# Experts stage of a latent-attention and mixture-of-experts block: ScalarE's high halves of the next weights, one part ahead of VectorE's low halves

## The chip, the cores and the metric

The kernel runs on one core of one Trainium2 chip. The metric is device time in microseconds, of whole executions of the program. The kernel before took 2787.75 us in the median of three runs (2778.78 to 2788.71).

## What is computed

One layer of a backbone block over 2048 latent tokens of width 1024 with 256 context tokens in front: latent attention with 8 heads, then a hierarchical mixture of experts, then a final norm. The change lies in the experts. Each token goes to the best of 4 groups and to the best 2 of its 8 experts; tokens are sorted by expert, and each expert computes on its own tokens:

```python
def expert_block(args):
    xe, e = args
    return (jax.nn.silu(xe @ w_gate[e]) * (xe @ w_up[e])) @ w_down[e]
```

There are 32 experts; `w_gate` and `w_up` are 1024 x 512 each, `w_down` is 512 x 1024, all float32. The result is weighted by the router's gate and added to the stream. So each expert brings 6 MB of weights that are used once.

## The kernel before

The program has five stages one after the other: `project`, `attend`, `route`, `experts` and `combine`. `experts` works on blocks of 64 tokens; an expert has at least two blocks (`MIN_BLOCKS`) and more where the router sent it more tokens, 80 blocks in all here. The count and the first block of an expert are read at run time by each engine from a table (L1912, L1913). Experts are taken in pairs: `par` is 0 for the even one and 1 for the odd one, and the converted weights have two buffers by `par`.

A float32 weight w is used as two float16 numbers: high = float16(64 w) and low = 64 w - high. ScalarE makes the high half (`weights_hi`, L1838), VectorE the low half from the raw weight and the high half (`weights_lo`, L1843), and it waits for that high half. Each of the three weights of an expert is loaded and converted in two parts of 1 MB (parts 0 and 1 of gate, up, down), so that six parts of the next expert are converted while this one is computed. TensorE multiplies high by high, low by high and high by low rows.

The raw weights stand in `raw`: gate has two buffers (by `par`), up and down have one each. In the profile gate's buffer of even experts and up's buffer are both called `shared`; gate's buffer of odd experts is `gate_raw`. SP issues the loads in a fixed order (`refill`, L1953): gate of three experts ahead, up and down of two experts ahead, each when VectorE has made the low half of the expert that held the buffer (`w_ready`).

For a block j, TensorE does: the products with gate and up (`hidden`, L2152, 48 matmuls of 128 x 512 into `gu_ps`), the transposes of the rows of block j+1 (`rows_T`), the products with down of block j-1 (`products`, L2165), and the transpose of the hidden rows (`hidden_T`). Before an expert's first `hidden` it waits for all its gate and up halves (`w_ready`, L2184), and from its second block on for the down halves.

For a block, ScalarE (`blk`, L2060) does the Silu on `gu_ps` (L2064, `act_g`), the high half of the next rows (L2053, `xThi`), "early" conversions, the high half of the transposed hidden rows (L2069, `hidThi`), "late" conversions. VectorE (`blk`, L2106) does the multiply into `hid` (L2111), the copy of the low rows (L2092, `xTlo`), early conversions, the low half of the hidden rows (L2117, `hidTlo`), the weighted output of block j-1 (L2098, `y_out`), late conversions. Which parts are early and late in the first and second block of an expert is written out by hand in one table for both engines, `SPLITS` (L1948):

```python
SPLITS = (((("gate", 0),), (("gate", 1), ("up", 0))), ((("up", 1),), (("down", 0), ("down", 1))))
```

An expert's third and later blocks convert nothing. POOL gathers the rows of a block ahead and scatters the outputs with an addition to the stream in memory.

Of the kernel before, what the change touches and what calls it, by code (L numbers as in the profile page):

```python
# [41 lines left out]
EXPERTS = GROUPS_E * PER_GROUP  # L42
# [1775 lines left out]
def weight_slot(keep, n, par, part):  # L1818

    k = WEIGHT_SHAPES[n][0] // 2  # L1820
    return keep["raw"][n][par if n == "gate" else 0][:, part * k:(part + 1) * k, :]


def weight_halves(keep, n, par, part):

    k = WEIGHT_SHAPES[n][0] // 2
    return [t[:, par, part * k:(part + 1) * k, :] for t in keep["w"][n]]
# [10 lines left out]
def weights_hi(act, keep, n, e, par, part):  # L1838
    act.wait_ge(keep["w_in"][n, part, par if n == "gate" else 0], 8 * (e - par) + 16 if n == "gate" else 16 * e + 16)
    act.activation(weight_halves(keep, n, par, part)[0], weight_slot(keep, n, par, part), ACT.Copy, scale=WS).then_inc(keep["w_hi"][n], 1)  # L1840
# [9 lines left out]
def experts(nc, io, keep):  # L1850
# [6 lines left out]
    with ctx:  # L1857
# [47 lines left out]
        def over_experts(eng, first, body):  # L1905


            first()

            def one(e, par):  # L1910
                index = lambda o: tables[0:1, ds(o + e, 1)] if not isinstance(e, int) else tables[0:1, o + e:o + e + 1]
                count = eng.value_load(index(BLOCKS_OF), min_val=MIN_BLOCKS, max_val=PBLK)  # L1912
                start = 0 if isinstance(e, int) and e == 0 else eng.value_load(index(FIRST_OF), min_val=MIN_BLOCKS, max_val=LAST_BLOCK)  # L1913
                last = isinstance(e, int) and e == EXPERTS - 1
                body(e, par, count + ((start + count) & 1) if last else count, start, last)

            one(0, 0)
            one(1, 1)
            with eng.Fori(1, EXPERTS // 2 - 1) as ee:
                one(2 * ee, 0)  # L1920
                one(2 * ee + 1, 1)
            one(EXPERTS - 2, 0)
            one(EXPERTS - 1, 1)
# [17 lines left out]
        def ring(t, j):  # L1941

            return t[:, ds(j & 1, 1), :].rearrange("p a n -> p (a n)") if not isinstance(j, int) else t[:, j & 1, :]
# [1 line left out]
        def row_of_block(j, column):  # L1945
            return slots[:, ds(j, 1), column] if not isinstance(j, int) else slots[:, j:j + 1, column]

        SPLITS = (((("gate", 0),), (("gate", 1), ("up", 0))), ((("up", 1),), (("down", 0), ("down", 1))))  # L1948
        block = ctx.enter_context(nc.Block())

        @block.sync
        def _(sp):
            def refill(n, e, par, part):  # L1953

                wait_alone(sp, w_ready[n], 2 * (e - (2 if n == "gate" else 1)) + part + 1, sp_passed)
                load_weights(sp, io, keep, n, e, par, part)

            sp.wait_ge(xe_in, 16)

            for n, e in (("up", 1), ("gate", 2), ("down", 1)):  # L1960
                for part in range(2):
                    refill(n, e, e % 2, part)
            with sp.Fori(0, EXPERTS // 2 - 2) as i:
                for par in range(2):
                    e = 2 * i + par
                    for n, ahead in (("gate", 3), ("up", 2), ("down", 2)):
                        for part in range(2):
                            refill(n, e + ahead, (par + ahead) % 2, part)
            for e in range(EXPERTS - 4, EXPERTS - 2):
                for n, ahead in (("gate", 3), ("up", 2), ("down", 2)):  # L1970
                    for part in range(2):
                        if e + ahead < EXPERTS:
                            refill(n, e + ahead, (e + ahead) % 2, part)
# [73 lines left out]
        @block.scalar  # L2047
        def _(act):
            act.preload_act_table(ACT.Silu)

            def rows_hi(j):
                act.wait_ge(x_full, j + 1)
                act.activation(xT[0][:, :, :], x_ps[0][:, :].rearrange("p (k t) -> p k t", k=DC), ACT.Copy).then_inc(x_hi, 1)  # L2053

            def first():
                rows_hi(0)
                for part in range(2):
                    weights_hi(act, keep, "down", 0, 0, part)

            def blk(j, split, early=(), late=()):  # L2060
                act.wait_ge(g_full, j + 1)
                if not (isinstance(j, int) and j == 0):
                    act.wait_ge(hid_ready, j)
                act.activation(act_g[:, :], gu_ps[:, 0:HALF_FF], ACT.Silu, scale=1 / WS).then_inc(act_ready, 1)  # L2064
                rows_hi(j + 1)
                for n, part in early:
                    split(n, part)
                act.wait_ge(h_full, j + 1)
                act.activation(hidT[0][:, :, :], h_ps[:, 0:HALF_FF].rearrange("p (k t) -> p k t", k=FC), ACT.Copy).then_inc(h_hi, 1)  # L2069
                for n, part in late:  # L2070
                    split(n, part)

            def body(e, par, count, start, last):
                split = lambda n, part: weights_hi(act, keep, n, e + 1, 1 - par, part)
                for i, (early, late) in enumerate(SPLITS):
                    blk(start + i, split, *((), ()) if last else (early, late))
                with act.If(count > MIN_BLOCKS):
                    with act.Fori(MIN_BLOCKS, count) as k:
                        blk(start + k, split)

            over_experts(act, first, body)

        @block.vector
        def _(dve):
            for signal in (y_ready, y_free):
                dve.sem_inc(signal, 1)
            dve.memset(xe[:, :, :], 0.0).then_inc(xe_clear, 1)
            dve.tensor_copy(ident16[:, :], ident[:, :]).then_inc(ident_ready, 1)

            def rows_lo(j):  # L2090
                dve.wait_ge(x_full, j + 1)
                dve.tensor_copy(xT[1][:, :, :], x_ps[1][:, :].rearrange("p (k t) -> p k t", k=DC)).then_inc(x_lo, 1)  # L2092

            def outputs(j):
                dve.wait_ge(y_full, j + 1)
                dve.wait_ge(y_free, j + 1)
                gate = slots[:, :, :].bitcast(F32)[:, ds(j, 1), GATE] if not isinstance(j, int) else slots[:, :, :].bitcast(F32)[:, j:j + 1, GATE]
                dve.scalar_tensor_tensor(out=ring(y_out, j), in0=y_ps[:, :], scalar=gate, in1=g2b[:, :],  # L2098
                                         op0=ALU.mult, op1=ALU.mult).then_inc(y_ready, 1)

            def first():
                rows_lo(0)
                for part in range(2):
                    weights_lo(dve, keep, "down", 0, 0, part)

            def blk(j, split, early=(), late=()):  # L2106
                zeroth = isinstance(j, int) and j == 0
                dve.wait_ge(act_ready, j + 1)
                if not zeroth:
                    dve.wait_ge(h_full, j)  # L2110
                dve.scalar_tensor_tensor(out=hid[:, :], in0=gu_ps[:, HALF_FF:FF], scalar=1 / WS, in1=act_g[:, :],  # L2111
                                         op0=ALU.mult, op1=ALU.mult).then_inc(hid_ready, 1)
                rows_lo(j + 1)
                for n, part in early:
                    split(n, part)
                dve.wait_ge(h_hi, j + 1)
                dve.tensor_tensor(hidT[1][:, :, :], h_ps[:, 0:HALF_FF].rearrange("p (k t) -> p k t", k=FC), hidT[0][:, :, :],  # L2117
                                  ALU.subtract).then_inc(h_ready, 1)
                if not zeroth:
                    outputs(j - 1)  # L2120
                for n, part in late:
                    split(n, part)

            def body(e, par, count, start, last):
                split = lambda n, part: weights_lo(dve, keep, n, e + 1, 1 - par, part)
                for i, (early, late) in enumerate(SPLITS):
                    blk(start + i, split, *((), ()) if last else (early, late))
                with dve.If(count > MIN_BLOCKS):
                    with dve.Fori(MIN_BLOCKS, count) as k:
                        blk(start + k, split)  # L2130
                if last:
                    outputs(start + count - 1)

            over_experts(dve, first, body)

        @block.tensor
# [229 lines left out]
```

## Time and profile before

| | us |
|---|---|
| median of 3 runs | 2787.75 |
| lowest, highest | 2778.78, 2788.71 |
| the profiled execution's own time | 2786.7 |
| its span, first to last instruction | 2785.1 |
| TensorE busy (share of the span) | 2478.9 (89%) |
| VectorE busy | 1634.5 (59%) |
| ScalarE busy | 1466.0 (53%) |
| GpSimd busy | 1108.1 (40%) |

The profiled execution takes 1.6 us more than its span, for what lies around the first and the last instruction. Engines are PE (TensorE; PEld is its weight load), DVE (VectorE), ACT (ScalarE), POOL (GpSimd) and SP. A row of the waits or of a timeline names the instruction that stood idle and, behind the arrow, what ended its wait; "issue" is time in which an engine waited for nothing that the profile shows.

### The profile page before, as it was taken

What the parts mean: (1) busy time and instruction counts of PE and PEld (TensorE: products, weight loads), DVE (VectorE), ACT (ScalarE), POOL (GpSimd) and SP (SyncE); (2) the same over time, 40 slices, a digit from 0 to 9 for tenths busy, and PEclk for the clock granted to TensorE, in tenths of its full rate; (3) what the DMA queues carried; (4) which work ended last, traced back from release to release, by engine and by line L of the source; (5) the groups of instructions that cost most, each with busy time, mean ns of one, the idle gap of its engine ahead of it and who ended that gap; (6) DMA issues with size and microseconds to landing.
All of it is one profiled execution on the core that took longest, in us unless ns stands there. A gap on an engine that the chain in (4) does not pass through costs nothing. (4 is left out here: it accounts for less than half of the span.)

```text
span 2785.1 us, 56277 instructions
## 1 busy us (share of the span) xinstructions
PE 2478.9 (89%) x18693; PEld 1474.6 (53%) x18694; DVE 1634.5 (59%) x2879; ACT 1466.0 (53%) x2197; POOL 1108.1 (40%) x737
## 2 busy tenths in 40 slices
PE   6888889999999999999999969992899999999991
PEld 2455446666665666666666635552454555455440
DVE  3566645454545545454545534655787777876773
ACT  3566555565665656564655612332666555655653
POOL 0000026354554535454554500112455655655551
PEclk9999999999999999999999989995999999999996
DMA  7222138586785858586775863334999899998967
GB/s 262 91 91 91 45 74 163 105 158 127 139 160 111 154 96 164 101 159 121 138 147 107 161 204 125 121 122 157 347 326 343 258 286 310 327 312 242 312 188 267
DMA packets 767095, 502.17 MB, mean 180 GB/s; under 512 B 622482, under 2 KB 640570, under 8 KB 766992
## 3 DMA queue, kind: packets, MB, share of 16 engines
q1 hardware_dynamic: 742544, 458.17, 60.7%
q0 software_dynamic: 24496, 43.30, 7.3%
q8 instruction: 30, 0.49, 0.1%
q14 instruction: 25, 0.20, 0.0%
HBM read 303.82 MB, written 56.74 MB: 129 GB/s over the span
## 5 line engine op out<-in xcount | busy, mean ns | idle before, releaser
L874 POOL TENSOR_TENSOR attend_split<-attend_prob,attend_split 128x1024 f16<-128x1024 f32 (+1 forms) x256 | 601.4, 2369 | 602.8 <-ACT attend_split L932 602.8
L925 ACT ACTIVATE attend_prob<-attend_s_ps,attend_neg_max 128x1024 f32<-128x1024 f32 (+1 forms) x384 | 343.2, 897 | 412.3 <-DVE attend_neg_max L1025 412.3
L1019 DVE TENSOR_REDUCE attend_mx<-attend_s_ps 128x1 f32<-128x512 f32 (+1 forms) x640 | 393.3, 635 | 130.4 <-PE attend_s_ps L1140 116.2
L1152 PE MATMUL attend_o_ps<-attend_v,attend_pT 128*128 128x256 f16 x2304 | 399.3, 275 | 22.8 <-DMA attend_pT<-attend_split 19.1
L1154 PE MATMUL attend_o_ps<-attend_v,attend_pT 128*128 128x128 f16 x2304 | 391.9, 220 | 0.0
L932 ACT ACTIVATE attend_split<-attend_prob 128x1024 f16<-128x1024 f32 (+1 forms) x256 | 297.2, 1161 | 4.2
L2160 PE MATMUL experts_gu_ps<-gate_up_hi,experts_xThi 128*64 128x512 f16 x1280 | 257.2, 388 | 46.2 <-DVE gate_up_lo L1846 33.2
L1994 POOL DMA_INDIRECT x<-experts_y_out,experts_target x80 | 194.1, 2427 | 155.6 <-DVE experts_y_out L2098 118.4
L2160 PE MATMUL experts_gu_ps<-gate_up_lo,experts_xThi 128*64 128x512 f16 x1280 | 256.0, 386 | 0.0
L1152 PEld LDWEIGHTS attend_o_ps<-attend_v,attend_pT 128*128 128x128 f16 x2304 | 226.7, 98 | 55.3 <-DMA attend_pT<-attend_split 18.1
L2160 PE MATMUL experts_gu_ps<-gate_up_hi,experts_xTlo 128*64 128x512 f16 x1280 | 255.9, 385 | 0.0
L1136 PE MATMUL attend_s_ps<-attend_kThi,attend_qThi 128*128 128x512 f16 (+1 forms) x640 | 231.1, 361 | 13.0 <-ACT attend_prob L925 11.9
L1846 DVE SCALAR_TENSOR_TENSOR gate_up_lo<-shared,gate_up_hi 128x2048 f16<-128x2048 f32 x96 | 218.6, 2290 | 39.9 <-ACT gate_up_hi L1840 39.9
L1137 PE MATMUL attend_s_ps<-attend_kTlo,attend_qThi 128*128 128x512 f16 (+1 forms) x640 | 230.5, 360 | 0.0
L1138 PE MATMUL attend_s_ps<-attend_kThi,attend_qTlo 128*128 128x512 f16 (+1 forms) x640 | 230.2, 360 | 0.0
L1139 PE MATMUL attend_s_ps<-krT_hi,qrT 128*128 128x512 f16 (+1 forms) x640 | 230.1, 360 | 0.0
L1140 PE MATMUL attend_s_ps<-krT_lo,qrT 128*128 128x512 f16 (+1 forms) x640 | 230.0, 359 | 0.0
L1154 PEld LDWEIGHTS attend_o_ps<-attend_v,attend_pT 128*128 128x128 f16 x2304 | 226.9, 98 | 2.1
L1039 DVE TENSOR_SCALAR attend_o_out<-attend_o_ps,attend_inv 128x128 f32<-128x128 f32 x128 | 44.9, 351 | 280.6 <-PE attend_o_ps L1154 280.6
L1989 POOL DMA_INDIRECT experts_xe<-h,experts_source x83 | 152.3, 1834 | 102.8 <-issue 64.0
L1840 ACT ACTIVATE gate_up_hi<-shared 128x2048 f16<-128x2048 f32 x96 | 181.1, 1902 | 18.3 <-DMA shared<-in_w_gate 16.7
L2064 ACT ACTIVATE experts_act_g<-experts_gu_ps 128x256 f32<-128x256 f32 x80 | 30.7, 384 | 224.0 <-PE experts_gu_ps L2160 224.0
(284 smaller groups left out, 4767.6 us busy)
## 6 DMA issues: line engine op xcount, KB each, us to landing
shared<-in_w_up SPq DMA_DIRECT2D x64, 1024.0 KB, 7.8
down_raw<-in_w_down SPq DMA_DIRECT2D x64, 1024.0 KB, 9.2
shared<-in_w_gate SPq DMA_DIRECT2D x32, 1024.0 KB, 6.2
gate_raw<-in_w_gate SPq DMA_DIRECT2D x32, 1024.0 KB, 6.1
shared<-in_mod_w SPq DMA_DIRECT2D x8, 2048.0 KB, 8.1
project_x_t<-in_xc SPq DMA_DIRECT2D x9, 1024.0 KB, 8.6
attn<-attend_o_out SPq DMA_DIRECT2D x128, 64.0 KB, 1.6
gate_up_hi<-attn SPq DMA_DIRECT2D x16, 512.0 KB, 3.9
```

The costliest lines, as they stand in the source:

```text
L874: pool.tensor_tensor(split[part][par][:, 1, :], prob[:, cols[part][0]:cols[part][1]], split[part][par][:, 0, :], ALU.subtract).then_inc(lo ...
L925: act.activation(prob[:, k0:k1], row[:, k0:k1], ACT.Exp, bias=neg_max[:, 1:2], scale=SOFTMAX_SCALE, accum_out=rsum[:, n:n + 1]).then_inc(s ...
L932: act.activation(split[part][par][:, 0, :], prob[:, cols[part][0]:cols[part][1]], ACT.Copy).then_inc(hi_ready[part], 1)
L1019: step.did(dve.tensor_reduce(mx[:, c:c + 1], s_ps[:, c, 0:SB[c][1]], AX.X, ALU.max))
L1136: pe.matmul(out, qT[0][:, q], kT[0][:, keys], start=True, stop=False)
L1137: pe.matmul(out, qT[0][:, q], kT[1][:, keys], start=False, stop=False)
L1138: pe.matmul(out, qT[1][:, q], kT[0][:, keys], start=False, stop=False)
L1139: pe.matmul(out, r, krT[0][:, keys], start=False, stop=False)
L1140: pe.matmul(out, r, krT[1][:, keys], start=False, stop=True).then_inc(s_full, 1)
L1152: pe.matmul(o_ps[:, 0:2 * VD], pT[part][par][:, j, :], v[:, key, :, :].rearrange("p a n -> p (a n)"), start=(key == 0), stop=False)
L1154: ins = pe.matmul(o_ps[:, 0:VD], pT[part][par][:, n + j, :], v[:, key, 0, :], start=False, stop=(key == KT - 1))
L2160: ins = pe.matmul(gu_ps[lanes[h], :], xT[rows][:, c, :], keep["gate_up"][low][:, par, k, :, h * HALF_FF:(h + 1) * HALF_FF], start=(c == 0 ...
```

## The change

ScalarE and VectorE get a table each. VectorE's (`SPLITS_LO`) is the old one. ScalarE's (`SPLITS_HI`) is the same sequence moved forward by one part: gate 1, up 0, up 1 in the first block, down 0, down 1 in the second. Gate part 0 of the expert after next is converted behind all blocks of an expert, and for expert 1 ahead of the stage's first block.

```diff
-        SPLITS = (((("gate", 0),), (("gate", 1), ("up", 0))), ((("up", 1),), (("down", 0), ("down", 1))))
+        SPLITS_HI = (((("gate", 1),), (("up", 0), ("up", 1))), ((("down", 0),), (("down", 1),)))
+        SPLITS_LO = (((("gate", 0),), (("gate", 1), ("up", 0))), ((("up", 1),), (("down", 0), ("down", 1))))
...
                 rows_hi(0)
                 for part in range(2):
                     weights_hi(act, keep, "down", 0, 0, part)
+                weights_hi(act, keep, "gate", 1, 1, 0)
...
                 split = lambda n, part: weights_hi(act, keep, n, e + 1, 1 - par, part)
-                for i, (early, late) in enumerate(SPLITS):
+                for i, (early, late) in enumerate(SPLITS_HI):
                     blk(start + i, split, *((), ()) if last else (early, late))
                 with act.If(count > MIN_BLOCKS):
                     with act.Fori(MIN_BLOCKS, count) as k:
                         blk(start + k, split)
+                if not (isinstance(e, int) and e >= EXPERTS - 2):
+                    weights_hi(act, keep, "gate", e + 2, par, 0)
...
                 split = lambda n, part: weights_lo(dve, keep, n, e + 1, 1 - par, part)
-                for i, (early, late) in enumerate(SPLITS):
+                for i, (early, late) in enumerate(SPLITS_LO):
                     blk(start + i, split, *((), ()) if last else (early, late))
```

ScalarE's queue in the two blocks of an even expert, from behind the first Silu, before (the conversions are those of the odd expert that follows; `shared` is up's raw buffer here):

```order
L2053 ACTIVATE experts_xThi<-experts_x_pshi 128x512
L1840 ACTIVATE gate_up_hi<-gate_raw 128x4x512
L2069 ACTIVATE experts_hidThi<-experts_h_ps 128x256
L1840 ACTIVATE gate_up_hi<-gate_raw 128x4x512
L1840 ACTIVATE gate_up_hi<-shared 128x4x512
L2064 ACTIVATE experts_act_g<-experts_gu_ps 128x256
L2052 REGISTER_ALU
L2053 ACTIVATE experts_xThi<-experts_x_pshi 128x512
L1840 ACTIVATE gate_up_hi<-shared 128x4x512
L2069 ACTIVATE experts_hidThi<-experts_h_ps 128x256
L1840 ACTIVATE experts_down_hi<-down_raw 128x2048 x2
```

and now:

```order
L2056 ACTIVATE experts_xThi<-experts_x_pshi 128x512
L1840 ACTIVATE gate_up_hi<-gate_raw 128x4x512
L2073 ACTIVATE experts_hidThi<-experts_h_ps 128x256
L1840 ACTIVATE gate_up_hi<-shared 128x4x512 x2
L2068 ACTIVATE experts_act_g<-experts_gu_ps 128x256
L2055 REGISTER_ALU
L2056 ACTIVATE experts_xThi<-experts_x_pshi 128x512
L1840 ACTIVATE experts_down_hi<-down_raw 128x2048
L2073 ACTIVATE experts_hidThi<-experts_h_ps 128x256
L1840 ACTIVATE experts_down_hi<-down_raw 128x2048
```

The first block has both parts of up behind gate part 1, and the second has one part of down ahead of `hidThi` and one behind it. Gate part 0 has left the first block. It stands at the end of the expert before, behind the loop over further blocks (L2081, L2082) and ahead of the register loads for the next expert; here at the end of an odd expert, for the odd expert after next:

```order
L2082 REGISTER_ALU
L2082 COMPARE_AND_BRANCH
L2081 UNCONDITIONAL_BRANCH
L1840 ACTIVATE gate_up_hi<-gate_raw 128x4x512
L1919 REGISTER_ALU
L1919 COMPARE_AND_BRANCH
```

Nothing moved on VectorE, TensorE, POOL or SP.

## Rows read from the trace of the kernel before


**Rows 1.** Windows, the experts' stage: busy time, clock granted, DMA share, GB/s.
```profile
1950.00:2728.00 778.00, 726.81 (x6536) 387.72 (x6533) 579.66 (x507) 446.60 (x428) 443.78 (x404) 0.98 0.91 292
```

**Rows 2.** Waits of the experts' stage: us in total, times, longest us.
```profile
DVE gate_up_lo L1846 <- ACT gate_up_hi L1840: 59.1, 62, 1.7
...
PE experts_gu_ps L2160 <- DVE gate_up_lo L1846: 33.2, 17, 2.1
...
PE experts_gu_ps L2160 <- issue: 11.9, 13, 1.2
```

**Rows 3.** Timeline of ACT, a two-block expert: start us, us, instruction, idle before.
```profile
2069.48 0.38 ACT L2064 ACTIVATE experts_act_g<-experts_gu_ps 128x256 f32<-128x256 f32 x1 [3.42 <-PE experts_gu_ps L2160]
...
2070.53 1.90 ACT L1840 ACTIVATE gate_up_hi<-shared 128x2048 f16<-128x2048 f32 x1
2073.11 0.38 ACT L2069 ACTIVATE experts_hidThi<-experts_h_ps 128x256 f16<-128x256 f32 x1 [0.68 <-PE experts_h_ps L2149]
2073.40 3.70 ACT L1840 ACTIVATE gate_up_hi<-shared 128x2048 f16<-128x2048 f32 x2
2078.42 0.39 ACT L2064 ACTIVATE experts_act_g<-experts_gu_ps 128x256 f32<-128x256 f32 x1 [1.32 <-PE experts_gu_ps L2160]
...
2079.46 1.90 ACT L1840 ACTIVATE gate_up_hi<-shared 128x2048 f16<-128x2048 f32 x1
...
2082.33 3.70 ACT L1840 ACTIVATE experts_down_hi<-down_raw 128x2048 f16<-128x2048 f32 x2
2089.45 0.38 ACT L2064 ACTIVATE experts_act_g<-experts_gu_ps 128x256 f32<-128x256 f32 x1 [3.42 <-PE experts_gu_ps L2160]
```

**Rows 4.** Timeline of DVE, the same expert.
```profile
2069.90 0.42 DVE L2111 SCALAR_TENSOR_TENSOR experts_hid<-experts_gu_ps,experts_act_g 128x256 f32<-128x256 f32 x1 [0.78 <-ACT experts_act_g L2064]
2070.24 0.68 DVE L2092 CAST experts_xTlo<-experts_x_pslo 128x512 f16<-128x512 f32 x1
2072.47 2.29 DVE L1846 SCALAR_TENSOR_TENSOR gate_up_lo<-shared,gate_up_hi 128x2048 f16<-128x2048 f32 x1 [1.54 <-ACT gate_up_hi L1840]
2074.68 0.42 DVE L2117 TENSOR_TENSOR experts_hidTlo<-experts_h_ps,experts_hidThi 128x256 f16<-128x256 f32 x1
2075.01 0.74 DVE L2098 SCALAR_TENSOR_TENSOR experts_y_out<-experts_ye_ps,experts_slots,g2b 128x512 f32 x1
2075.67 4.49 DVE L1846 SCALAR_TENSOR_TENSOR gate_up_lo<-shared,gate_up_hi 128x2048 f16<-128x2048 f32 x2
2080.07 0.42 DVE L2111 SCALAR_TENSOR_TENSOR experts_hid<-experts_gu_ps,experts_act_g 128x256 f32<-128x256 f32 x1
2080.40 0.68 DVE L2092 CAST experts_xTlo<-experts_x_pslo 128x512 f16<-128x512 f32 x1
2081.40 2.29 DVE L1846 SCALAR_TENSOR_TENSOR gate_up_lo<-shared,gate_up_hi 128x2048 f16<-128x2048 f32 x1 [0.32 <-ACT gate_up_hi L1840]
...
2084.60 4.49 DVE L1846 SCALAR_TENSOR_TENSOR experts_down_lo<-down_raw,experts_down_hi 128x2048 f16<-128x2048 f32 x2
```

**Rows 5.** Timeline of PE, two borders that wait for VectorE.
```profile
1972.76 0.41 PE L2160 MATMUL experts_gu_ps<-gate_up_hi,experts_xThi 128*64 128x512 f16 x2 [0.57 <-DVE gate_up_lo L1846]
...
2084.04 0.41 PE L2160 MATMUL experts_gu_ps<-gate_up_hi,experts_xThi 128*64 128x512 f16 x2 [2.03 <-DVE gate_up_lo L1846]
```

**Rows 6.** Windows, the first and the last half-clock stretch behind a long gap.
```profile
1994.47:1997.88 3.41, 3.41 (x17) 1.69 (x19) 3.41 (x3) 1.90 (x2) 0.15 (x2) 0.50 1.05 345
...
2697.62:2701.03 3.41, 3.33 (x16) 1.69 (x18) 3.41 (x4) 2.07 (x2) 2.42 (x2) 0.50 0.23 67
```

**Rows 7.** Windows in two-block experts: 20 us, and 2 us within it.
```profile
2078.00:2098.00 20.00, 17.97 (x168) 9.75 (x164) 17.36 (x15) 13.53 (x12) 11.92 (x11) 1.00 1.03 348
...
2089.00:2091.00 2.00, 2.00 (x23) 1.05 (x21) 1.11 (x3) 1.38 (x3) 0.58 (x3) 1.00 1.03 396
```

**Rows 8.** Loads of down and up in the stage, from issue to landing.
```profile
DMA to landing us min/median/max: 7.2/9.2/13.9
...
shared<-in_w_up SPq DMA_DIRECT2D x60, 1024.0 KB, 7.8
```

## The prediction

> **What bounds the kernel now.** I read first where the time of the experts' stage lies, since the change touches only that stage. It is 778.0 us of the 2785.1 us span, and TensorE is busy in 726.8 of them [rows 1]: the stage is bound by TensorE except for gaps before the first matmul of an expert. The view of waits says what ends those gaps [rows 2]: VectorE's low halves (`gate_up_lo`) 33.2 us in 17 waits, and "issue", TensorE's own sequencer, 11.9 us in 13 waits, or 0.92 us each. The reader should see that these are two kinds of border between experts. One of the 17 is a short one of 0.57 us at the start of the stage [rows 5]; the other 16 are (33.2 - 0.57) / 16 = 2.04 us each, as the one of 2.03 us shown [rows 5]. They follow experts of two blocks. The 13 follow experts with more blocks, where the low halves have long been done and TensorE still needs 0.92 us to leave its loop and load the next expert's block count and start.
>
> Then I read one two-block expert on ScalarE [rows 3] and on VectorE [rows 4]. Call S0 the start of the Silu of its first block (2069.48) and S1 that of its second (2078.42, 8.94 later). The next expert's Silu comes 11.03 after S1, so the border costs 11.03 - 8.94 = 2.09 us. TensorE waits for the low half of up, part 1, which VectorE starts at 2081.40, S1+2.98. VectorE is late for two reasons: it stood idle 1.54 us before the low half of gate, part 0 (the high half came from ScalarE only just before), and 0.32 us before the low half of up, part 1 [rows 4]. All such waits of VectorE on ScalarE are 59.1 us in 62 waits, two for each of the 31 conversions [rows 2].
>
> **The change, step by step.** It removes and adds no conversion; ScalarE does every high half one part earlier in the same sequence, and gate part 0 of the expert after next at the end of an expert. VectorE's order is as before.
>
> VectorE, with durations and spacings from [rows 4]. The multiply into `hid` starts at S0+0.42, the cast `xTlo` at S0+0.76, and it frees the engine 0.68 later (spacing of 2080.40 and the idle start at 2081.40 - 0.32). Low gate part 0 now starts at once, S0+1.44, and ends at S0+3.7. `hidTlo` needs ScalarE's `hidThi`, which starts at S0+3.63 for 0.38 [rows 3]: S0+4.05 instead of S0+5.20, so 1.15 is gained and 0.4 of the 1.54 becomes a wait for `hidThi`. Output, low gate 1 and low up 0 take 0.33 + 0.66 + 4.40 from there: S0+9.44, or S1+0.50 for the second `hid` (before: 2080.07, S1+1.65). Then 0.33 + 0.68, with the high half there already: low up 1 starts at S1+1.51 instead of S1+2.98, 1.47 us earlier.
>
> TensorE would be released 1.47 us earlier, which leaves 2.03 - 1.47 = 0.56 us of the gap. But the 0.92 us of its sequencer runs in the same gap, and after two-block experts it has the same branch and the same two register loads to make. **What is late next is the sequencer.** So each of the 16 gaps falls from 2.04 to 0.92: 1.12 x 16 = **17.9 us**. The bounds are 0.56 (VectorE alone decides, 1.48 x 16 = 23.7 us) and 1.2, the longest issue wait (0.84 x 16 = 13.4 us); I take the mean of the nearest rows, the 13 borders that have no wait for VectorE. The short one of 0.57 us I count at nothing, as it is under the 0.92 already.
>
> The clock. Directly behind five of the 16 long gaps TensorE's granted clock is at the lower level, 1.2 instead of 2.4 GHz, for 3.41 us; the first and last of the five are shown [rows 6]. What TensorE did before each fall was to stand idle for 2.03 to 2.1 us. Each costs half its length, 1.7 us, in all 8.5. Behind none of the 13 issue gaps does the clock fall. When the long gaps become such gaps, I take it that the five falls go: **8.5 us**; bounds 0 and 8.5.
>
> ScalarE. Per two-block expert it makes the same six conversions. At the end of an expert it now runs one more before the next Silu: high down 1 starts at S1+3.91, 1.80 a piece, so high gate 0 ends near S1+7.6; the next Silu is due at S1+9.9. It is covered by 2.2 us. If that cover were gone, each us would be a us of the path. Before `hidThi` stands one conversion as before, now down part 0 in the second block.
>
> The loads. A high half taken earlier needs its load earlier, and the up and down buffers are single: a load starts when the low half is done. For down part 0 the time between was from 2084.60 + 2.29 (end of the first of the two) to the next expert's high half at 2082.33 + 19.97: 15.4 us. Now the low half ends at S1+7.4, and the high half runs in front of `hidThi` at S1+18.8+1.04: 12.4 us. Down part 1 has from S1+9.6 to S1+22.7, 13.1 us, up part 1 from S1+3.8 to S1+15.6, 11.8 us. Landings take 9.2 us for down and 7.8 for up in the median, 13.9 at most for down [rows 8]. So 3 to 4 us of slack are left where there were 6 to 8. The traffic also grows: in 20 us of such experts the DMA moved 348 GB/s with its engines wholly busy, 6.96 MB per expert [rows 7]; at a period of 18.9 us that is 368 GB/s. A stretch of 2 us shows 396 GB/s [rows 7], so I hold it to be possible, with later landings in the longest runs of two-block experts. I put 1 us for that; bounds 0 and the whole 17.9.
>
> The Trainium skill (DMA: Bandwidth & Descriptors, "Where 436 GB/s comes from") states that for transfers between HBM and SBUF the HBM side binds at about 358 GB/s per core. By it 6.96 MB need 19.4 us and the period could not fall to 18.9; the gain of the gaps would be 8.5 us instead of 17.9. The trace's 396 GB/s over 2 us does not agree, though its mean of 348 over 20 us does.
>
> SP's issues come at the same places in its queue, earlier in time. POOL's gathers and scatters follow TensorE's and VectorE's progress and keep their order. Sum: 17.9 + 8.5 - 1.0 = 25.4 us off the profiled execution's own 2786.7, which gives 2761.3. That execution stands 1 us under the median of the runs, so I predict **2761 us**.
>
> **Rivals.**
> Clock unchanged: the five falls of the clock come with the work of these experts and not with the gap. Against it: all five stand right behind a long gap. For it: eleven long gaps have none, so a fall is no sure mark of a gap. Time: 2786.7 - 17.9 = 2769.
> The loads bound it: if the 348 GB/s of [rows 7] were the rate that the DMA can keep up, the period stays at 20 us, ScalarE waits for landings and the gaps stay: 2787; with a rate between, about 358 GB/s, 16 x 0.53 = 8.5 us go: 2778. Against it: the slack of 3 us pays for an excess of 0.5 to 1.1 us an expert over three to six of them, and 13 of the 29 borders in [rows 2] (17 - 1 and 13) belong to longer experts, whose further blocks convert nothing and let the queue drain.
> Slower: high down part 0 waits for its load in front of `hidThi`, and behind it on ScalarE stand `hidThi` and down part 1; VectorE's `hidTlo`, output and both low halves of down follow. VectorE works some 17.3 of the 18.9 us, so 1.6 us of delay are absorbed; the loss begins when landings pass 12.4 + 1.6 = 14.0 us and passes the gain at 15.1. At 16.5 us it would be 1.4 x 16 = 22 us slower, 2809. Now they take 9.2, and the longest is 13.9 [rows 8].
> The change does not do what it says: the high halves are earlier but VectorE, or a late Silu behind the added high gate 0, still ends the gaps; 2787.
>
> **How the numbers follow.** Forecast 0.68; clock unchanged 0.14; loads 0.12; slower 0.04; no effect 0.02. About 0.5%, 14 us or 2774, is what a measurement of this kernel can tell from no change. Faster by more: the first two, less 0.04 for a small gain at both bounds (13.4 us without the clock), 0.78. Slower: 0.04 and 0.01 of the loads, 0.05. The rest, 0.17, is within. The forecast's own bounds are 2786.7 - 23.7 - 8.5 = 2754.5 and, with the clock, 2769. The range goes from 2753 to 2779, which takes in the loads' partial case and leaves out its full one, the slower one and no effect.
>
> **What would show it.** VectorE's waits on ScalarE's high halves fall from 59.1 us to nearly nothing. TensorE's waits for `gate_up_lo` fall from 17 to a few, and its issue waits rise from 13 to about 29, near 0.9 us each. Silu to Silu over a border is 9.9 instead of 11.03. TensorE's clock in the stage after 1990 us has no stretch at the lower level. The stage is 26 us shorter. I am wrong if ScalarE shows waits for DMA before its high halves of some us in sum, if down landings pass 12 us, or if gaps of 2 us remain.

## The result and the profile after

| | before | after |
|---|---|---|
| median, us | 2787.72 (4 runs) | 2739.56 (4 runs) |
| lowest, highest | 2778.78, 2788.71 | 2739.33, 2748.12 |
| the profiled execution's own time | 2786.7 | 2739.33 |
| first Silu of the experts' stage | 1956.9 | 1949.8 |
| last Silu | 2722.6 | 2675.4 |
| between them | 765.7 | 725.6 |

The ratio to the kernel before is 0.9839, 95% interval 0.9822 to 0.9856. Two more measurements of the same kernel gave 0.9862 (0.9841 to 0.9882) and 0.9846 (0.9831 to 0.9861). The profiled executions differ by 47.4 us. Of these 40.1 lie between the stage's first and last Silu, and 7.1 lie ahead of the stage, where the code is the same.

The experts' stage in the view of windows [rows 1]:

```profile
1943.00:2681.00 738.00, 719.84 (x6538) 379.90 (x6536) 583.62 (x507) 447.20 (x428) 462.48 (x404) 0.99 0.95 308
```

It is 738 us instead of 778, with TensorE idle for 18 us instead of 51. The waits in it (waiting instruction, what ended the wait, us in total, times, longest), beside [rows 2]:

```profile
DVE experts_hidTlo L2123 <- ACT experts_hidThi L2073: 63.6, 76, 2.6
...
PE experts_gu_ps L2166 <- DVE gate_up_lo L1846: 11.7, 16, 2.2
...
ACT gate_up_hi L1840 <- DMA shared<-in_w_up: 5.6, 5, 1.9
ACT experts_down_hi L1840 <- DMA down_raw<-in_w_down: 3.2, 4, 1.1
...
PE experts_gu_ps L2166 <- issue: 0.8, 4, 0.4
```

VectorE's 62 waits for high halves of gate and up are gone. Its waits for `hidThi` grow from 19 with 30.0 us in all to 76 with 63.6 us. These cost nothing where VectorE is ahead, but the 0.41 us in the first block of a two-block expert are followed by no idle time of VectorE up to low up 1, so they are part of the 0.62 us that TensorE still waits. TensorE's waits for `gate_up_lo` are still 16, but take 11.7 us instead of 33.2. And its issue waits, 11.9 us in 13 before, are all but gone. ScalarE now waits 8.8 us for landings, where it had no such wait.

A two-block expert on ScalarE (start us, us, instruction, idle before), beside [rows 3]; S0 is 2057.82 and S1 2066.76:

```profile
2057.82 0.38 ACT L2068 ACTIVATE experts_act_g<-experts_gu_ps 128x256 f32<-128x256 f32 x1 [2.01 <-PE experts_gu_ps L2166]
...
2061.45 0.38 ACT L2073 ACTIVATE experts_hidThi<-experts_h_ps 128x256 f16<-128x256 f32 x1 [0.68 <-PE experts_h_ps L2155]
2061.73 3.70 ACT L1840 ACTIVATE gate_up_hi<-shared 128x2048 f16<-128x2048 f32 x2
2066.76 0.38 ACT L2068 ACTIVATE experts_act_g<-experts_gu_ps 128x256 f32<-128x256 f32 x1 [1.32 <-PE experts_gu_ps L2166]
...
2067.80 1.90 ACT L1840 ACTIVATE experts_down_hi<-down_raw 128x2048 f16<-128x2048 f32 x1
...
2070.67 1.90 ACT L1840 ACTIVATE experts_down_hi<-down_raw 128x2048 f16<-128x2048 f32 x1
2072.47 1.90 ACT L1840 ACTIVATE gate_up_hi<-gate_raw 128x2048 f16<-128x2048 f32 x1
2076.37 0.38 ACT L2068 ACTIVATE experts_act_g<-experts_gu_ps 128x256 f32<-128x256 f32 x1 [2.01 <-PE experts_gu_ps L2166]
```

High down 0 (S1+1.04), `hidThi`, high down 1 (S1+3.91) and high gate 0 (S1+5.71) come where the prediction has them, and the next Silu is at S1+9.61, where it was S1+11.03 before and S1+9.9 in the prediction. The same expert on VectorE, beside [rows 4]:

```profile
2058.24 0.42 DVE L2117 SCALAR_TENSOR_TENSOR experts_hid<-experts_gu_ps,experts_act_g 128x256 f32<-128x256 f32 x1 [0.45 <-ACT experts_act_g L2068]
...
2059.18 2.28 DVE L1846 SCALAR_TENSOR_TENSOR gate_up_lo<-shared,gate_up_hi 128x2048 f16<-128x2048 f32 x1
2061.87 0.42 DVE L2123 TENSOR_TENSOR experts_hidTlo<-experts_h_ps,experts_hidThi 128x256 f16<-128x256 f32 x1 [0.41 <-ACT experts_hidThi L2073]
2062.34 0.75 DVE L2104 SCALAR_TENSOR_TENSOR experts_y_out<-experts_ye_ps,experts_slots,g2b 128x512 f32 x1
...
2067.40 0.42 DVE L2117 SCALAR_TENSOR_TENSOR experts_hid<-experts_gu_ps,experts_act_g 128x256 f32<-128x256 f32 x1
2067.74 0.68 DVE L2098 CAST experts_xTlo<-experts_x_pslo 128x512 f16<-128x512 f32 x1
2068.34 2.28 DVE L1846 SCALAR_TENSOR_TENSOR gate_up_lo<-shared,gate_up_hi 128x2048 f16<-128x2048 f32 x1
```

Low gate 0 starts at once, `hidTlo` waits 0.41 us for `hidThi`, `hid` of the second block is at S1+0.64 and low up 1 at S1+1.58 without a wait.

The loads after, down and then up, beside [rows 8]:

```profile
DMA to landing us min/median/max: 7.4/10.7/17.1
...
shared<-in_w_up SPq DMA_DIRECT2D x60, 1024.0 KB, 10.0
```

The landings are later: 10.7 us in the median for down where it was 9.2, 17.1 at most where it was 13.9, and 10.0 for up where it was 7.8. Two periods of the longest run of two-block experts, and its last one, in the view of windows (the last two numbers are DMA share and GB/s), beside [rows 7]:

```profile
2057.80:2094.90 37.10, 35.86 (x330) 19.47 (x331) 34.94 (x28) 27.05 (x24) 25.27 (x21) 1.00 1.06 353
...
2113.50:2132.00 18.50, 18.50 (x174) 9.59 (x174) 17.04 (x14) 12.30 (x13) 12.89 (x11) 1.00 1.06 359
```

### The profile page after: what moved, and what is told of

The parts are those of the page before. It is cut to its first block and busy times, and to the rows that moved or that the text cites. A ratio compares the mean times of both kernels' runs of the same rounds, so it can differ in the third digit from the quotient of the medians.

```text
span 2737.7 us, 56277 instructions
## 1 busy us (share of the span) xinstructions
PE 2463.8 (90%) x18693; PEld 1463.4 (53%) x18694; DVE 1638.0 (60%) x2879; ACT 1466.5 (54%) x2197; POOL 1126.7 (41%) x737
## 5 line engine op out<-in xcount | busy, mean ns | idle before, releaser
L2166 PE MATMUL experts_gu_ps<-gate_up_hi,experts_xThi 128*64 128x512 f16 x1280 | 252.4, 384 | 13.7 <-DVE gate_up_lo L1846 11.7
L1992 POOL DMA_INDIRECT experts_xe<-h,experts_source x83 | 161.1, 1941 | 96.0 <-issue 67.2
L1373 POOL DMA_INDIRECT slots<-route_tok,route_r_dest_i x32 | 33.0, 1033 | 276.4 <-DVE route_r_dest_i L1762 267.6
```

Source lines behind the costliest of these rows:

```text
L2166: ins = pe.matmul(gu_ps[lanes[h], :], xT[rows][:, c, :], keep["gate_up"][low][:, par, k, :, h * HALF_FF:(h + 1) * HALF_FF], start=(c == 0 ...
```

## Why the issue waits went

The forecast left the issue waits behind longer experts in place. These rows show what they hung on. First the last block of a three-block expert before: VectorE's low half of down and `hid`,

```profile
2148.38 2.29 DVE L1846 SCALAR_TENSOR_TENSOR experts_down_lo<-down_raw,experts_down_hi 128x2048 f16<-128x2048 f32 x1
2150.58 0.42 DVE L2111 SCALAR_TENSOR_TENSOR experts_hid<-experts_gu_ps,experts_act_g 128x256 f32<-128x256 f32 x1
```

then the first register load of TensorE's sequencer for the next expert (the view of line L1912 in 2150.0 to 2153.5; min/median/max, then first and last start),

```profile
L1912 PEldq TENSOR_LOAD <-tables x1: 450/450/450, 2151.4 to 2151.4; - x1
```

and TensorE's last transposes and the next expert's first matmul:

```profile
2152.09 0.44 PE L2149 MATMUL experts_h_ps<-ident,experts_hid 128*128 128x128 f32 x2
2153.36 0.41 PE L2160 MATMUL experts_gu_ps<-gate_up_hi,experts_xThi 128*64 128x512 f16 x2 [0.83 <-issue]
```

The load starts at 2151.4, 0.4 us after `hid` ended at 2151.00. The matmul starts 2.36 us after that end, 0.83 us after TensorE's own work was done. TensorE's transposes of `hid` came only at 2152.09, so `hid` was in time for the array, but its sequencer had stood at the wait for `hid` (in `hidden_T`) and could take up the next expert's loads only then. `hid` was late, at 2150.58, since VectorE was still at the low halves of down. The same place behind a three-block expert after the change:

```profile
2185.98 0.42 DVE L2117 SCALAR_TENSOR_TENSOR experts_hid<-experts_gu_ps,experts_act_g 128x256 f32<-128x256 f32 x1
```

```profile
L1912 PEldq TENSOR_LOAD <-tables x1: 363/363/363, 2186.8 to 2186.8; - x1
```

```profile
2188.57 0.44 PE L2155 MATMUL experts_h_ps<-ident,experts_hid 128*128 128x128 f32 x2
2188.93 0.41 PE L2166 MATMUL experts_gu_ps<-gate_up_hi,experts_xThi 128*64 128x512 f16 x2
```

`hid` starts 0.57 us after the Silu instead of 1.65 us after it, the load starts at 2186.8, and the matmul follows the transposes at 2188.93, 0.36 us after they start and with no wait. So both kinds of gap, the one that names VectorE and the one that names "issue", had the same cause: VectorE's delay.

The trace of the kernel before held a test of this. Fourteen experts have more than two blocks, and only 13 have an issue wait behind them. The fourteenth is the one expert of four blocks. By its last block VectorE has caught up, and `hid` starts 0.41 us after the Silu (2501.33):

```profile
2501.74 0.43 DVE L2111 SCALAR_TENSOR_TENSOR experts_hid<-experts_gu_ps,experts_act_g 128x256 f32<-128x256 f32 x1 [4.09 <-ACT experts_act_g L2064]
```

Behind it TensorE makes the same branch and the same two register loads, the next Silu comes 8.93 us later, and there is no gap.

## The experiments

The theory, A: VectorE's schedule decides both kinds of gap, and falls of TensorE's clock follow gaps of 2 us. The rivals: B, the issue gaps belong to the sequencer alone; C, the parts of the change add up; D, the loads bound the changed kernel; E, the falls of the clock are not bound to the gaps. Here is what all the kernels gave. The numbers are worked out from the starts of the 80 Silus of each profile: the border is the median time from the last Silu of an expert to the first of the next, 8.93 us where TensorE has no gap, and falls are stretches of TensorE's clock at 1.2 GHz behind these 28 borders.

| kernel | first Silu | first to last | border, 15 two-block experts | border, 13 longer | falls |
|---|---|---|---|---|---|
| before | 1956.9 | 765.7 | 11.03 | 9.85 | 4 |
| after | 1949.8 | 725.6 | 9.62 | 8.93 | 0 |
| e1_after_again | 1958.9 | 725.4 | 9.62 | 8.93 | 0 |
| e9_after_5 | 1961.5 | 723.3 | 9.62 | 8.93 | 0 |
| e2_gate0_only | 1962.8 | 768.0 | 11.09 | 9.86 | 5 |
| e3_rest_only | 1960.3 | 747.2 | 10.24 | 9.40 | 0 |
| e4_late_hid | 1959.5 | 757.3 | 9.62 | 10.71 | 3 |
| e5_late_hid_half | 1965.1 | 737.2 | 9.66 | 9.69 | 0 |
| e6_both_ahead | 1956.6 | 723.1 | 9.09 | 8.93 | 0 |
| e10_both_5 | 1957.4 | 724.7 | 9.09 | 8.93 | 1 |
| e7_after_half_loads | 1962.5 | 718.2 | 9.62 | 8.98 | 0 |
| e8_both_half_loads | 1956.9 | 712.8 | 9.14 | 8.93 | 0 |
| e11_late_up1 | 1950.8 | 803.4 | 13.39 | 10.56 | 12 |

The first two experts are outside the two columns, since they wait for their first rows, and so is the expert of four blocks: its border is 8.93 or 8.94 us in every kernel but e4 (10.53) and e5 (9.52). A column is a median, and where most of its borders hold a fall, as the 13.39 of e11 does, the fall's 1.7 us are in it. Another fall stands behind the border after the second expert in most profiles, those of before and after among them.

**The changed kernel again**, no edit, twice:

> The changed kernel once more, to see how much of the 47 us lies ahead of the experts' stage. If the 7 us by which the profiled execution was early at the stage's first Silu are not from the change, the first Silu here is anywhere between 1945 and 1960 us, and the stage from first to last Silu is again 725 to 727 us. If they are from the change, the first Silu is again near 1950, and the kernel before run beside it near 1957 each time.

> The changed kernel beside e10 on the same chip: a ratio to the kernel before of 0.984 to 0.988.

The medians of e1 and e9 were 2749.6 and 2747.46 us beside 2787.35 and 2789.76 for the kernel before. The first Silu lies between 1950 and 1962 us with the same kernel, and the stage takes 723 to 726 us each time. So the 7.1 us ahead of the stage are not the change's, and its gain is 40 us; the first ratio owes part of its size to them.

**Gate part 0 ahead alone:**

```diff
-        SPLITS_HI = (((("gate", 1),), (("up", 0), ("up", 1))), ((("down", 0),), (("down", 1),)))
+        SPLITS_HI = (((), (("gate", 1), ("up", 0))), ((("up", 1),), (("down", 0), ("down", 1))))
```

> Only gate part 0 is converted ahead; the other high halves stay where they were. Theory A (VectorE's schedule decides, and the two waits are in series): VectorE no longer waits 1.54 us before low gate 0, but then waits for high gate 1 (ends S0+5.8) and for high up 1 (ends S1+2.94), so low up 1 starts at S1+2.98 as before, TensorE's 16 gaps stay at 2.0 us and the issue gaps at 0.9 us: the stage stays at 765 us, the time within 3 us of the kernel before. Rival C (the parts of the change add up): 16 x 1.15 = 18 us or more are gained here.

The time was 2787.99 us, ratio 1.0005 (0.9993 to 1.0017). The waits:

```profile
DVE gate_up_lo L1846 <- ACT gate_up_hi L1840: 38.1, 61, 1.7
PE experts_gu_ps L2166 <- DVE gate_up_lo L1846: 33.4, 17, 2.1
...
PE experts_gu_ps L2166 <- issue: 12.3, 13, 1.4
```

This piece of the change alone brings nothing. VectorE's waits for high halves fall from 59.1 to 38.1 us, but TensorE's two rows are those of before: the 1.54 us are given back in later waits, 0.41 us for `hidThi`, 0.58 ahead of low gate 1 and 0.64 ahead of low up 1, which starts only with its high half as before. C falls.

**The rest without gate part 0:**

```diff
-        SPLITS_HI = (((("gate", 1),), (("up", 0), ("up", 1))), ((("down", 0),), (("down", 1),)))
+        SPLITS_HI = (((("gate", 0),), (("gate", 1), ("up", 0), ("up", 1))), ((("down", 0),), (("down", 1),)))
...
-                weights_hi(act, keep, "gate", 1, 1, 0)
...
-                if not (isinstance(e, int) and e >= EXPERTS - 2):
-                    weights_hi(act, keep, "gate", e + 2, par, 0)
```

> Gate part 0 stays in the first block; up and down go one part ahead. Theory A: only the 0.32 us wait before low up 1 goes, low up 1 starts at S1+2.66, the 16 gaps fall from 2.04 to 1.7 us (5 us) and the issue gaps behind longer experts by the same 0.32 (4 us): the stage is 756 us, 9 us less, plus or minus 2 us for falls of the clock. Rival B (the issue gaps belong to TensorE's sequencer alone): only 5 us are gained, issue waits stay 13 at 0.92 us. Rival C (parts add up to the whole with e2): about 22 us.

The time was 2770.55 us, ratio 0.9935 (0.9916 to 0.9954), 17 us less where 9 were expected.

```profile
PE experts_gu_ps L2163 <- DVE gate_up_lo L1846: 27.0, 16, 2.7
...
PE experts_gu_ps L2163 <- issue: 6.5, 13, 1.0
```

TensorE's gap at a two-block border is 1.62 us where 1.7 was expected, and the issue waits are half of before, as A has it and B has not. What the expectation missed is the clock: with gaps of 1.62 us none of the four falls behind these borders is left, 4 x 1.7 = 6.8 us. The border column of e3 flatters it: with one conversion more in the first block ScalarE gives the second block's Silu 0.37 us late (9.31 us behind the first instead of 8.94), and the border is counted from there. Per two-block expert 0.42 us are gained, 6.2 us in all, and with 5.4 us behind the longer experts and the clock's 6.8 this gives the stage's 18.5. 17 and 0 make less than the whole change's 38 (e1, on the same chip), so the two parts need each other.

**`hid` late, in blocks where TensorE has time for it** (`delay` is true in the loop over an expert's third and later blocks; `idle` is a buffer of its own, 128 x 2048 and in the second kernel 128 x 1024):

```diff
+                if delay:
+                    dve.memset(idle[:, :], 0.0)
                 dve.scalar_tensor_tensor(out=hid[:, :], in0=gu_ps[:, HALF_FF:FF], scalar=1 / WS, in1=act_g[:, :],
```

> The changed kernel with one VectorE memset of 128x2048 (some 1.8 us) ahead of the multiply into hid in the third and later blocks of an expert. TensorE does not need that hid for another 2.7 us. Theory A (TensorE's sequencer stands at the wait of hidden_T until hid is there, and only then reaches the register loads): hid is 1.8 us later than in the changed kernel, 0.6 later than in the kernel before, so the issue gaps behind the 13 longer experts come back at 1.3 to 1.6 us, 17 to 20 us in all, and the 16 gaps behind two-block experts stay at 0.62. Rival B (the issue gaps do not depend on hid): they stay away, Silu to Silu over these borders is 8.93 as in the changed kernel.

> As e4 with a memset of half the size, 128x1024, some 0.9 us. Theory A: the issue gap is what is left of (end of hid, then 2.4 us for the sequencer's branch and register loads, 2.7 with the pair loop's branch) after TensorE's own work, which ends at S+3.6 in the last block. With hid ending at S+1.8 that is 0.6 to 0.9 us behind each of the 13 longer experts, some 10 us in all beside the changed kernel, and the same as before the change. Rival B: 8.93 from Silu to Silu, no gap.

Waits of e4, then of e5:

```profile
PE experts_gu_ps L2169 <- issue: 25.4, 14, 2.2
...
PE experts_gu_ps L2169 <- DVE gate_up_lo L1846: 12.8, 16, 2.6
```

```profile
PE experts_gu_ps L2169 <- DVE gate_up_lo L1846: 12.7, 16, 2.4
...
PE experts_gu_ps L2169 <- issue: 11.0, 14, 1.1
```

The issue waits are back: 25.4 us in e4 and 11.0 in e5, where the changed kernel has 0.8. The borders behind longer experts are 10.71 and 9.69, 1.78 and 0.76 us over 8.93; for e5 that is in the range of A, for e4 it is 0.2 over it. The single gaps of e4 are 1.69 to 1.75 us in nine cases and 2.12 to 2.15 in four. The borders behind two-block experts stay at 9.62 and 9.66. Each ran once (2780.82 and 2766.23 us), with 32 and 12 us more from first to last Silu than the changed kernel. B falls: VectorE's `hid` sets the issue gaps. In e4 three of the 13 have a fall of the clock behind them, two of the four long ones and one of 1.75 us.

**Half the load.** In the stage each load moves the first half of its rows (the refill calls `load_weights` with `part_of` 2). The other half of the raw buffer keeps older weights, so e7 and e8 show times and not the block's result:

```diff
+    m = k // part_of
...
-    v = (v[ds(e, 1)] if not isinstance(e, int) else v[e:e + 1])[:, :, part * k:(part + 1) * k, :]
-    sp.dma_start(weight_slot(keep, n, par, part), v.rearrange("a p k n -> p (a k) n")).then_inc(
+    v = (v[ds(e, 1)] if not isinstance(e, int) else v[e:e + 1])[:, :, part * k:part * k + m, :]
+    sp.dma_start(weight_slot(keep, n, par, part)[:, 0:m, :], v.rearrange("a p k n -> p (a k) n")).then_inc(
```

> The changed kernel with loads of half the size in the experts' stage (each part loads only the first half of its rows; the rest of the raw buffer keeps older weights). Theory A: ScalarE's waits for landings (8.6 us) are gone, but the borders stay at 9.62, because VectorE ends them; the stage shrinks by no more than 1 us, plus up to 3 us in the first five blocks. Rival D (the loads bound the changed kernel): the borders shrink and the stage by 5 us or more.

Landings of down in e7:

```profile
DMA to landing us min/median/max: 3.4/3.7/5.1
```

Landings fall from 10.7 to 3.7 us and the borders stay at 9.62. From the fifth Silu on the stage takes 682.3 us, in the changed kernel 681.8. All of ScalarE's 8.8 us of waits for landings lie in that stretch, and they cost nothing there; D falls. The first five blocks were 8 us shorter (35.8 instead of 43.8), more than the 3 expected: at the start of the stage loads do bind.

**High halves two parts ahead, low halves one** (the additions in `first` are left out):

```diff
-        SPLITS_HI = (((("gate", 1),), (("up", 0), ("up", 1))), ((("down", 0),), (("down", 1),)))
-        SPLITS_LO = (((("gate", 0),), (("gate", 1), ("up", 0))), ((("up", 1),), (("down", 0), ("down", 1))))
+        SPLITS_HI = (((("up", 0),), (("up", 1), ("down", 0))), ((("down", 1),), ()))
+        SPLITS_LO = (((("gate", 1),), (("up", 0), ("up", 1))), ((("down", 0),), (("down", 1),)))
...
                 if not (isinstance(e, int) and e >= EXPERTS - 2):
-                    weights_hi(act, keep, "gate", e + 2, par, 0)
+                    for part in range(2):
+                        weights_hi(act, keep, "gate", e + 2, par, part)
...
+                if not (isinstance(e, int) and e >= EXPERTS - 2):
+                    weights_lo(dve, keep, "gate", e + 2, par, 0)
```

> The high halves two parts ahead of the old order and the low halves one part ahead: low gate 0 of the expert after next ends an expert, low up 1 falls into the first block. Theory A: VectorE no longer ends TensorE's gaps behind two-block experts. If only VectorE bounds them, 16 x 0.69 = 11 us are gained beside the changed kernel. If the loads bound a period of 17.9 us (6.96 MB in it are 389 GB/s, where 348 was the mean before), ScalarE waits for landings by tens of us in sum and the gain is under 5 us or negative. I expect the second in the longest runs of two-block experts and the first in single ones: 4 to 8 us gained.

> e6 again. Its stage was 2.3 us shorter than the changed kernel's in one profile each; if that is all, the ratio lies about 0.001 under that of e9 and their intervals overlap, for the loads take back most of what the 16 gaps of 0.62 us give.

> e6 with loads of half the size, as in e7. Theory A: with both causes gone, no gap over 0.2 us is left behind two-block experts, Silu to Silu is 8.9 to 9.0 everywhere, and the stage is 11 us shorter than in e7. Whatever e6 falls short of this is the price of the loads.

e6 took 2746.51 us, ratio 0.9858 (0.9838 to 0.9879), beside e1's 0.9862. e10 took 2745.93 us, ratio 0.9839 (0.9821 to 0.9857), beside 0.9846 of e9. So it is the same time as the changed kernel's within the measurement, though the borders fell from 9.62 to 9.09. The waits of e10, and its longest run of two-block experts in the view of windows:

```profile
ACT experts_down_hi L1840 <- DMA down_raw<-in_w_down: 18.6, 12, 4.7
...
ACT gate_up_hi L1840 <- DMA shared<-in_w_up: 10.5, 8, 3.1
...
PE experts_gu_ps L2171 <- issue: 4.0, 5, 2.1
```

```profile
2060.00:2114.00 54.00, 51.86 (x478) 27.54 (x474) 48.25 (x39) 36.95 (x34) 39.84 (x31) 1.00 1.06 356
```

ScalarE waits 29 us for landings. Behind three of them in a row its Silu is late, and TensorE stands 2.44 us for `hid` and then 2.12 us at "issue". Between the two the clock falls, for 6.83 us; this is the one fall of e10 in the table:

```profile
2114.38 0.44 PE L2160 MATMUL experts_h_ps<-ident,experts_hid 128*128 128x128 f32 x2 [2.44 <-DVE experts_hid L2120]
2116.94 0.64 PE L2171 MATMUL experts_gu_ps<-gate_up_hi,experts_xThi 128*64 128x512 f16 x2 [2.12 <-issue]
```

```profile
2115.02:2121.85 6.83, 4.91 (x24) 2.53 (x26) 6.83 (x5) 5.00 (x4) 2.80 (x2) 0.50 1.07 353
```

And in the run of 54 us the DMA moves 356 GB/s, with its engines busy all the time. With half the load (e8) the stage from the fifth Silu on takes 674.4 us, 8 us less than e7; with the whole load e6 takes 679.0 and e10 681.5. So of those 8 us the loads take back 5 to 7. e8 missed its own number too: 5.4 us under e7 over the whole stage instead of 11, since VectorE waits 0.59 us for ScalarE's high gate 0 at the end of 13 experts (its two-block borders are 9.14 and not 8.94), and its start was 2.6 us slower.

**A long gap put back.** The memset of 128 x 2048 ahead of low up 1 in the second block of every expert:

```diff
                 rows_lo(j + 1)
+                if delay:
+                    dve.memset(idle[:, :], 0.0)
                 for n, part in early:
```

> The changed kernel with a memset of 1.76 us on VectorE ahead of low up 1 in each expert's second block. The 16 gaps behind two-block experts grow from 0.62 to about 2.3 us. Theory A on the clock (falls of the granted clock follow gaps of 2 us and more, and their going is part of the gain): some 4 to 8 falls come back behind these gaps, 1.7 us each. Rival E (the falls belong to some executions, not to the gaps): none or one after the first five blocks, as in the changed kernel. Theory A on the sequencer: the low halves of down and with them hid in a third block come 1.7 us later, less VectorE's slack of 0.4, so the issue gaps behind longer experts come back at 1 to 1.5 us.

It took 2817.88 us, in one run. One such gap with VectorE's memset ahead of it, and the stretch behind it in the view of windows (the third number from the end is the granted clock, as a share of 2.4 GHz):

```profile
2102.49 1.76 DVE L2122 MEMSET experts_idle<- 128x2048 f32 x1 [0.38 <-issue]
2106.74 0.41 PE L2169 MATMUL experts_gu_ps<-gate_up_hi,experts_xThi 128*64 128x512 f16 x2 [2.85 <-DVE gate_up_lo L1846]
```

```profile
2108.00:2111.40 3.40, 3.40 (x19) 1.88 (x16) 3.40 (x2) 0.00 (x0) 3.08 (x2) 0.51 1.01 377
```

The gaps came out at 2.7 to 3.1 us, more than the 2.3 expected, for VectorE stands 0.38 us at "issue" ahead of the memset, which the expectation left out: 0.62 + 0.38 + 1.7 = 2.7. There are 12 falls, 11 of them behind the 15 gaps at two-block borders; 4 to 8 were expected. The issue gaps behind the 13 longer experts are back at 1.5 to 1.9 us, and behind the expert of four blocks, where VectorE catches up, there is again none. Taken together, over the borders of the table: gaps of up to 1.4 us, no fall in any profile; 1.5 to 1.9 us, 2 falls in 37 (none behind the 15 of 1.62 us in e3, one of the nine in e4, one of the 13 in e11); 2.0 to 2.2 us, 11 in 35 (4 and 5 of 15 in before and e2, two of four in e4, none behind one in e6; e10's fall came ahead of its gap); 2.7 to 3.1 us, 11 in 15. E falls.

## Why the prediction was wrong

The forecast was 2761 us, with a range of 2753 to 2779; 2739.56 was measured. It had the sign and the engine, and its sum was too small: 25.4 us, where the stage gave 40.1 and the profiled execution another 7.1 that is not the change's.

- **VectorE's schedule** held. Low up 1 was expected at S1+1.51 and came at S1+1.58; the gap that VectorE leaves was expected at 0.56 us and is 0.62.
- **"What is late next is the sequencer"** failed. I took the 0.92 us of the issue waits as a length of its own, which would lie in every gap, and which would stay behind the longer experts. What the runs showed in its place is the remainder of VectorE's lateness seen from another queue: (end of `hid` + 2.4 us) against the end of TensorE's work. As `hid` came 1.1 us earlier, it vanished at all 28 borders. At the 15 two-block borders this gave 1.41 us each, 21.2 us, instead of 1.12 x 16 = 17.9; behind the 13 longer experts it gave 11.5 us (the sum of their borders, 128.9 before and 117.4 after) instead of nothing. e4 and e5 bring the gap back with `hid` alone. The prediction also counted 13 longer experts where there are 14; the one without a gap was the hint.
- **The clock** was right in kind and one fall too large: four of the five went, 6.6 us instead of 8.5. The fifth, behind the second expert, is there in two of the three profiles of the changed kernel too, behind the waits of the stage's start.
- **The loads** were put at 1 us and from the fifth Silu on cost none (e7), though the slack was used up: landings rose as far as 17.1 us and ScalarE waited 8.8 us in sum.
- **ScalarE's cover** behind high gate 0 was put at 2.2 us; its own numbers give 2.3, and 2.01 us are left. It held. And 2761.3 is the sum for an execution 1 us under the median, so the median by it is 2762; nothing hangs on either.
- The rest, 0.8 us, lies between the second and the fifth Silu.

21.2 + 11.5 + 6.6 + 0.8 = 40.1. Without the 7.1 us ahead of the stage the profiled execution would have taken 2746.4 us, still below the range. The range's lower end was built from the bounds of the 16 gaps and the clock, and held no case in which the 13 issue waits go, though the waits view showed them and the order of TensorE's queue (`hid`, then the register loads) could have told it.

The rule that I weighed, from the Trainium skill (DMA: Bandwidth & Descriptors, "Where 436 GB/s comes from"), that for transfers between HBM and SBUF the HBM side binds at about 358 GB/s: the trace agrees for means over a period or more. The windows of 18.5 us in the changed kernel's longest run show up to 359 GB/s, and e10's 54 us show 356; the 396 GB/s of [rows 7] hold for 2 us only. What did not follow is that the period could not fall under 19.4 us: it is 18.55 (2057.82 to 2076.37). In that run the DMA moved 353 GB/s over two periods, some 6.5 MB each where an expert needs 6.96 (an estimate from the windows), and the later landings show the shortfall adding up: the slack of the buffers pays for it until a longer expert comes. In e10 that slack is spent earlier, and there the rate of the loads does set the time, as e8 shows. Whether HBM or the DMA's engines, busy all the time, set that rate, no run shows.

## What to carry to other kernels

A wait that the profile puts down to "issue" is not yet the sequencer's own: look at the last wait that its queue passed before, and ask who released that, for a late release there costs even when the engine's array was not waiting for it. Where one engine's work is the input of another's in a chain of parts, shift the whole chain by a part; one piece of the shift alone (e2) moved the wait and gave nothing, and the rest alone (e3) gave 17 us of 38. And count what a closed gap gives twice, once for itself and once for the clock behind it.

## What the runs showed of the hardware

At the borders between experts TensorE's granted clock fell behind none of the gaps of up to 1.4 us, behind 2 of 37 of 1.5 to 1.9 us, behind 11 of 35 of 2.0 to 2.2 us and behind 11 of 15 of 2.7 to 3.1 us, each time to 1.2 GHz. The fall lasted 3.4 us, or 1.7 us of time; one in e11 and the one in e10, with more idle time inside, lasted 6.8. In windows of 18 to 54 us within runs of two-block experts the DMA moved 348 to 360 GB/s (336 at the start of one), and no more in e10, which asked for its loads sooner; over 2 us it reached 396 GB/s.
